# Modulation vectors: from matmuls in the weight stream to multiply-and-sum rows on VectorE

## The chip, the cores and the metric

The kernel runs on one core of a Trainium2 chip. The time is that of the device for one execution, in microseconds, as the median of three runs. Everything is computed in f32; matmuls whose operands are split into a high and a low part run as three products of fp32r operands. DVE is VectorE, ACT is ScalarE, PE is TensorE, POOL is GpSimd and SP is SyncE.

## The reference, cut to what matters

A first block (two kinds of attention, a cross attention, and 16 experts of which every token's gate picks two) is followed by a second block of two layers on 256 latent tokens and 256 context tokens, all of width 1024. The change concerns only the vectors by which the second block scales and shifts:

```
for l in range(2):
    mod   = silu(c)     @ w_mod[l] + b_mod[l]     # 1024 -> 6*1024, for the latents
    mod_c = silu(c_ctx) @ w_mod[l] + b_mod[l]     # the same weights, for the context
    sh1, sc1, ga1, sh2, sc2, ga2 = split(mod, 6);  ...the same of mod_c
    h = rmsnorm(x, g_norm1[l]) * (1 + sc1) + sh1;  ...projections, three mixers
    x = x + ga1 * (y @ w_out[l])
    x = x + ga2 * (relu((rmsnorm(x, g_norm2[l]) * (1 + sc2) + sh2) @ w_up[l])**2 @ w_down[l])
    # the context takes the same path in layer 0; in layer 1 it needs only sh1 and sc1
```

In the first block, ahead of all this:

```
y = sum over e of gate[:, e] * ((silu(t @ w_gate[e]) * (t @ w_up[e])) @ w_down[e])     # e = 0..15
```

## The kernel before, in words

All large weights come as one stream of 446 *pieces* of 128 x 1024 f32 (512 KB), in the order of their use. SP loads piece n into `ring` (four slots) once DVE has done with piece n-4 (L369). ACT rounds it to fp32r (`wh`, L408, `hi_part`), once PE has begun piece n-3. DVE takes the difference (`wl`, L1475, `lo_part`). PE multiplies with both (L876, `mm`, called by `prod` with three matmuls for each 128 x 128 block). Each engine's program is written out by hand, in order; ACT and DVE split a piece three pieces ahead of PE (`AHEAD`). Waits are on semaphores: `w_lo` counts pieces split, `piece_used` counts pieces that PE has begun.

**The expert loop** (`S_MOE`, a hardware loop of 8 turns, 2 experts each). `TURN` lists a turn's 24 pieces: for each expert gate0, gate1, up0, up1, down0, down1, and 12 *mod* pieces in between, two of them between up1 and down0, one between down0 and down1. A gate, up or down piece is 24 matmuls of 128 x 256. DVE multiplies silu of gate by the gating weight (L1750), multiplies up by that (L1755), ACT rounds the result (`hidh`, L617), and DVE takes the difference (`hidl`, L1757). down0 needs `hidl`. A mod piece is 2 x 512 columns of `w_mod` as the moving operand, with both silu vectors, high and low, as the stationary `cparts`; four pieces make one bank of 512 outputs. DVE transposes it (L1737) and adds the parts into `modv` (L1740). After the loop `modv` gets its bias, and `gmod` is made of it, for both layers.

**The MLP of a layer** (two halves; each 16 up pieces as 4 turns of 4, then 16 down pieces as 4 turns of 4). A piece has 24 matmuls of 128 x 512 in layer 0, 5.6 us of PE. In an up turn ACT and DVE make `hh` and `hl` (L830 to L835, L2023) behind each piece, alternating with the split parts. In a down turn two outputs are made, of two pieces each, in two banks. DVE's program for a down turn is `split_turn` (four split parts), then `down_turn`: two additions to `res` (L2051), which release the banks. PE begins output m of a turn when output m of the turn before has been added:

```
with dve.Fori(0, turns) as i:
    split_turn(i, 4, pd, AHEAD, AHEAD + 3)
    down_turn(i)
```

**POOL** issues two loads (the context, and layer 1's small weights `lw` once layer 0 has used its own, L386) and moves rows of the mixers' output.

The functions and names touched are `TURN`, `modulation` (DVE, expert loop), the `mod` branch of PE's loop, `add_to_res`, the bias behind the loop, and the program of POOL.

Of the kernel before, what the change touches and what calls it, by code (L numbers as in the profile page):

```python
# [16 lines left out]
F32 = mybir.dt.float32  # L17
# [10 lines left out]
NF = 8  # L28
# [18 lines left out]
N_MOE = 12 * NE  # L47
# [16 lines left out]
_COLS = [("ones", 128), ("g_mix", 8), ("g_mem", 8), ("eps", 1), ("tiny", 1), ("c", 16), ("b_forget", 1), ("ident", 128),  # L64
# [72 lines left out]
TURN = []  # L137
for _e in range(2):
    for _what in ("gate0", "mod", "gate1", "mod", "up0", "mod", "up1", "mod", "mod", "down0", "mod", "down1"):
        if _what == "mod":  # L140
            _n = [w for w, _, _ in TURN].count("mod")
            TURN.append(("mod", _n // 4, _n % 4))
        else:
            TURN.append((_what[:-1], _e, int(_what[-1])))
N_TURN = len(TURN)

MOD_STEPS = (8, 19, 23)
# [55 lines left out]
def build(nc, w_stream, table_in, small_in, x_in, mem_in, ctx_in, out):  # L203
    with ExitStack() as stack:
# [20 lines left out]
        lw = at("lw", [P, N_LCOLS], take(N_LCOLS))  # L225
        res = at("res", [P, KT, 2 * T], take(KT * 2 * T))
        uh = at("uh", [P, KT, 2 * T], take(KT * 2 * T), F32R)
# [10 lines left out]
        turned = at("turned", [32, 16, 32], rows_at)  # L238
# [4 lines left out]
        cparts = at("cparts", [P, 100], take(104), F32R)  # L243
# [12 lines left out]
        sbt = [at(f"sbt{i}", [P, 4, 512], w0 + 12288 + i * 2048) for i in range(2)]  # L256
        qx = at("qx", [P, KT, T], w0)
# [31 lines left out]
        bank = [stack.enter_context(nc.psum_tensor(f"bank{i}", [P, 512], F32)) for i in range(8)]  # L289
# [88 lines left out]
        @block.gpsimd  # L378
        def _(pool):

            pool.wait_ge(S("u_v"), normed("mem")[1])
            pool.dma_start(res[:, :, CTX], ctx_in).then_inc(S("ctx_in"), 16)

            for l in range(1, NL):
                pool.wait_ge(S("job_full"), JOBS.full(JOBS.number(f"va_{l - 1}", 3)))
                pool.dma_start(lw[:, :], small_in[l]).then_inc(S(f"lw_in{l}"), 16)  # L386

            for l in range(NL):
                cols = lin_cols(l)
                for j in range(2):  # L390
                    pool.wait_ge(S("u_l"), U_AT[f"y_{l}"] + MH + j + 1)
                    for q in range(4):
                        for dst, src in ((uh, yfh), (ul, yfl)):
                            pool.tensor_copy(dst[MD:P, 4 * j + q, cols],
                                             src[32 * q:32 * q + 32, j, cols]).then_inc(S("y_moved"), 1)


        @block.scalar
        def _(act):
# [105 lines left out]
            act.activation(small[:, 64:80], tab("c"), ACT.Exp, scale=-1.0).then_inc(S("c_exp"), 1)  # L505
# [365 lines left out]
        def _(pe):  # L871
# [287 lines left out]
            for j in range(4):  # L1159
                b = claim("moe_y", j)  # L1160
                mm(b[:, :], hidl[:, 0, 0:P], uh[:, 0, :], start=True, stop=False, skip_group_check=True)
            y0 = JOBS.number("moe_y")
            pe.wait_ge(S("gate_in"), NE // 2)
            pe.wait_ge(S("c_parts"), 1)
            with pe.Fori(0, NE // 2) as i:
                for step, (what, e, m) in enumerate(TURN):
                    n = S_MOE + step
                    if what in ("gate", "up"):
                        b = 4 if what == "gate" else 5
                        if what == "gate" and m == 0:  # L1170

                            pe.wait_ge(S("moe_lo"), i * 2 + (e + 1))
                        parts_turn(i, N_TURN, n)
                        for k in range(KT):
                            last = prod(bank[b][:, m * T:(m + 1) * T], n, k, uh[:, k, LAT], ul[:, k, LAT],
                                        k == 0, k == KT - 1)
                        if m == 1:
                            last.then_inc(S(f"moe_{what}"), 1)
                    elif what == "mod":

                        q, b = e, bank[6 + e % 2]
                        if m == 0:
                            pe.wait_ge(S("mod_in"), i * 3 + (2 if q == 2 else 1))
                        parts_turn(i, N_TURN, n)
                        for k in range(2):
                            c = cparts[:, 4 * (2 * m + k):4 * (2 * m + k) + 68]
                            mm(b[0:68, :], c, wh[:, n % RING, k * 512:(k + 1) * 512], start=(m + k == 0), stop=False)
                            last = mm(b[0:68, :], c, wl[:, n % RING, k * 512:(k + 1) * 512], start=False,
                                      stop=(m == 3 and k == 1))
                        if m == 3:  # L1190
                            last.then_inc(S("mod_full"), 1)
# [276 lines left out]
        def _(dve):  # L1468
# [105 lines left out]
            ch.link(ts(small[:, 64:80], small[:, 64:80], 1.0, None, ALU.add))  # L1574
            ch.link(dve.reciprocal(small[:, 64:80], small[:, 64:80]))
            ch.link(tt(small[:, 64:80], small[:, 64:80], tab("c"), ALU.mult))
            ch.link(ts(cparts[:, :], ones[:, 0:100], 0.0, None, ALU.mult))
            silu_c = small[:, 64:80].rearrange("p (k c) -> p k c", k=KT)
            cp = cparts[:, 0:32].rearrange("p (k c) -> p k c", k=KT)
            ch.link(dve.tensor_copy(cp[:, :, 0:2], silu_c))  # L1580
            tt(cp[:, :, 2:4], silu_c, cp[:, :, 0:2].bitcast(F32), ALU.subtract).then_inc(S("c_parts"), 1)
# [25 lines left out]
            for h in range(NF + 2):  # L1607
# [17 lines left out]
                if h >= 2:  # L1625
# [3 lines left out]
                    dve.tensor_copy(heads[r, 4 + g // 2, :], bank[7][r, 0:T]).then_inc(S("sb_out"), 1)  # L1629
                if h == 4:  # L1630
# [13 lines left out]
            def add_to_res(phase, name, first):  # L1644
                for s in range(4):
                    split(first + 2 * s + 1 + AHEAD - (s == 3))
                    b = full(dve, phase, s)
# [7 lines left out]
            add_to_res("out1", "xattn", S_OUT)  # L1655
            norm_tiles("xattn", res, "g_xattn", LAT, LAT)
            split(S_XQ + 7 + AHEAD)
# [10 lines left out]
            add_to_res("xo", "ffn", S_XO)  # L1668
# [59 lines left out]
            dve.memset(modv[:, 0:8], 0.0).then_inc(S("mod_in"), 1)  # L1728
            split(S_MOE + 2)
            dve.wait_ge(S("gate_in"), NE // 2)  # L1730
            with dve.Fori(0, NE // 2) as i:
                ch.loop(i, 2 + 3)

                def modulation(q):

                    dve.wait_ge(S("mod_full"), i * 3 + (q + 1))
                    ch.link(dve.transpose(turned[:, :, :].rearrange("p a b -> p (a b)"), bank[6 + q % 2][0:32, :]))  # L1737
                    for c in range(4):
                        o = modv[32 * c:32 * c + 32, bass.ds(i * 24 + 8 * q, 8)].rearrange("p (t w) -> p t w", w=2)
                        last = tt(o, turned[:, c:16:4, 0:2], turned[:, c:16:4, 2:4], ALU.add)  # L1740
                    last.then_inc(S("mod_in"), 1)
                    dve.wait_ge(S("mod_in"), i * 3 + (q + 2))

                for step, (what, e, m) in enumerate(TURN):
# [15 lines left out]

                    if step in MOD_STEPS:
                        modulation(MOD_STEPS.index(step))
# [11 lines left out]
            ch.link(tt(modv[:, :], modv[:, :], tab("b_mod"), ALU.add))  # L1774
            for l in range(NL):
                for k2 in range(2):
                    c = 2 * (l * 48 + 8 + 24 * k2)
                    ch.link(stt(gmod[:, 2 * l + k2, :], modv[:, c:c + 16], 1.0, tab(f"g{k2 + 1}_{l}"),
                                ALU.add, ALU.mult))

# [26 lines left out]
            for l in range(NL):  # L1807
# [206 lines left out]
                for half, name in enumerate("ab"):  # L2014
                    pu = p0 + N_IN2 + N_OUT2 + half * 32
                    h0 = (2 * l + half) * MC
                    split(pu + AHEAD - 1)
                    with dve.Fori(0, MC // 4) as i:
                        for j in range(4):
# [40 lines left out]
                    with dve.Fori(0, turns) as i:  # L2060
                        split_turn(i, 4, pd, AHEAD, AHEAD + 3)
                        down_turn(i)
# [4 lines left out]
                    lo_at[0] = pd + MC + AHEAD  # L2067
            dve.wait_ge(S("norm_rstd"), NORM["fin2"] + 1)
# [7 lines left out]
def pack(inputs):  # L2076
# [34 lines left out]
    mods = [s for l in range(NL) for s in moving(f["w_mod_2"][l], 0, 6 * D, 2, 512)]  # L2111
    mods = iter(mods)
    for turn in range(NE // 2):
        for what, e, m in TURN:
            if what == "mod":
                slots.append(next(mods))
            elif what == "down":
# [81 lines left out]
    put("c", np.stack([cols_of(f["c_2"][0]), cols_of(f["c_ctx_2"])], 2))  # L2199
# [23 lines left out]
    return {"w_stream": stream, "table": table, "small": small, "x": act_fm(f["x"]), "mem": act_fm(f["mem"]), "ctx": act_fm(f["ctx_2"])}  # L2223
# [14 lines left out]
```

## Time and profile before

| | us |
|---|---|
| time, median of three runs | 1906.58 (1900.94 to 1911.39) |
| span of the profiled execution | 1907.9 |
| PE busy | 1756.0 (92%) |
| DVE busy | 1065.6 (56%) |
| ACT busy | 917.4 (48%) |
| POOL busy | 19.3 (1%) |
| DMA | 242.39 MB, mean 127 GB/s |

The profile is of one execution. The span runs from its first to its last instruction; no other time of that execution is recorded, and the span lies inside the range of the three runs. A matmul's duration is modelled from its start and overlaps its neighbours, so the spacing of starts tells PE's pace. The expert loop lies at about 382 to 758 us, layer 0's MLP at 1111 to 1469 us.

### The profile page before, as it was taken

To read this page: it belongs to the slowest core of one execution; us is meant where nothing else is said; L and a number is where in the kernel's file an instruction comes from. 1 tells how busy PE (TensorE), PEld (TensorE's weight loads), DVE (VectorE), ACT (ScalarE), POOL (GpSimd) and SP (SyncE) were. 2 spreads that over 40 slices of the span, in tenths; PEclk is the share of its full clock that TensorE was granted. 3 is DMA by queue.
4 is the path that set the end of the run, shared out by engine and by line. 5 is a ranking of instruction groups with operands and counts; after the bars stand their busy time and mean duration, and the time that the engine had idled before them with its cause. 6 is when DMAs were issued, how large, how long until landed. Compare 5 with 4: busy or idle time off the path is not lost.

```text
span 1907.9 us, 27992 instructions
## 1 busy us (share of the span) xinstructions
PE 1756.0 (92%) x10050; PEld 1434.1 (75%) x10050; DVE 1065.6 (56%) x1646; ACT 917.4 (48%) x1397; POOL 19.3 (1%) x38
## 2 busy tenths in 40 slices
PE   6999979799999998699899989999998898989997
PEld 6976468788888887477543668888886795579997
DVE  5534364577777778692376453333334955555454
ACT  5534344456666666534456254224422454547462
POOL 0000000000000000000020000000000001000000
PEclk9999689899999999799988989999999999789999
DMA  7632022277778887123000222223222240025552
GB/s 259 203 103 89 0 89 94 95 240 261 267 269 267 269 266 270 36 91 120 15 1 1 75 69 97 96 93 96 91 99 77 89 155 0 1 97 190 173 188 90
DMA packets 68307, 242.39 MB, mean 127 GB/s; under 512 B 7312, under 2 KB 10512, under 8 KB 68112
## 3 DMA queue, kind: packets, MB, share of 16 engines
q1 hardware_dynamic: 67824, 239.71, 37.8%
q0 software_dynamic: 416, 1.77, 0.3%
q8 instruction: 45, 0.74, 0.2%
q14 instruction: 22, 0.18, 0.0%
HBM read 240.40 MB, written 1.05 MB: 127 GB/s over the span
## 4 chain that ended last, share of the span: by engine, by line
PE 72%; DVE 12%; ACT 6%; DMA 5%; issue 4%; DVEq 0%; SPq 0%; ACTq 0%
PE bank L876 71%; DMA ring<-in_w_stream 5%; DVE wl L1475 3%; ACT wh L408 2%; DVE uv L1515 1%; DVE sq L1493 1%; DVE sq L1551 1%; DVE small L1542 1%; PE bank L1034 1%; ACT sq L436 1%; DVE turned L1737 0%; ACT rstd L446 0%; ACT sq L772 0%; DVE eg L1755 0%; ACT rstd L448 0%
## 5 line engine op out<-in xcount | busy, mean ns | idle before, releaser
L1475 DVE TENSOR_TENSOR wl<-ring,wh 128x1024 fp32r<-128x1024 f32 x446 | 538.7, 1224 | 342.9 <-ACT wh L408 331.6
L876 PE MATMUL bank<-uh,wh 128*128 128x256 f32 (+3 forms) x1840 | 589.8, 321 | 43.5 <-DVE ul L1504 21.7
L408 ACT ACTIVATE wh<-ring 128x1024 fp32r<-128x1024 f32 x446 | 465.0, 1054 | 329.3 <-PE bank L876 284.9
L876 PE MATMUL bank<-ul,wh 128*128 128x256 f32 (+3 forms) x1840 | 584.7, 318 | 0.0
L876 PE MATMUL bank<-uh,wl 128*128 128x256 f32 (+3 forms) x1840 | 583.6, 317 | 0.0
L876 PEld LDWEIGHTS bank<-uh,wh 128*128 128x128 f32 (+1 forms) x1840 | 350.7, 191 | 88.4 <-issue 48.0
L876 PEld LDWEIGHTS bank<-ul,wh 128*128 128x128 f32 (+1 forms) x1840 | 351.2, 191 | 28.3
L876 PEld LDWEIGHTS bank<-uh,wl 128*128 128x128 f32 (+1 forms) x1840 | 350.7, 191 | 26.5
L876 PE MATMUL bank<-hh,wh 128*128 128x512 f32 (+1 forms) x512 | 172.7, 337 | 0.8
L876 PE MATMUL bank<-hl,wh 128*128 128x512 f32 (+1 forms) x512 | 172.1, 336 | 0.0
L876 PE MATMUL bank<-hh,wl 128*128 128x512 f32 (+1 forms) x512 | 172.1, 336 | 0.0
L2023 DVE TENSOR_TENSOR hl<-sq,hh 128x512 f32 (+1 forms) x64 | 35.8, 559 | 136.4 <-ACT hh L835 136.4
L876 PEld LDWEIGHTS bank<-hh,wh 128*128 128x128 f32 x512 | 97.2, 190 | 12.0 <-issue 2.0
L876 PEld LDWEIGHTS bank<-hl,wh 128*128 128x128 f32 x512 | 97.2, 190 | 10.0
L876 PEld LDWEIGHTS bank<-hh,wl 128*128 128x128 f32 x512 | 97.2, 190 | 9.9
L830 ACT ACTIVATE sq<-bank 128x512 f32<-128x512 f32 (+1 forms) x64 | 31.3, 489 | 113.9 <-PE bank L876 113.9
L876 PE MATMUL bank<-hidh,wh 128*128 128x256 f32 x256 | 74.9, 292 | 8.4 <-DVE hidl L1757 7.4
L876 PE MATMUL bank<-sq,table 128*128 128x256 f32 (+3 forms) x64 | 34.3, 653 | 51.2 <-DVE sq L1493 40.1
L876 PE MATMUL bank<-wh,cparts 128*68 128x512 f32 x192 | 75.5, 393 | 0.8 <-DVE modv L1740 0.8
L876 PE MATMUL bank<-wl,cparts 128*68 128x512 f32 x192 | 75.5, 393 | 0.0
L876 PE MATMUL bank<-hidh,wl 128*128 128x256 f32 x256 | 72.4, 283 | 0.0
L876 PE MATMUL bank<-hidl,wh 128*128 128x256 f32 x256 | 72.4, 283 | 0.0
(240 smaller groups left out, 2041.1 us busy)
## 6 DMA issues: line engine op xcount, KB each, us to landing
ring<-in_w_stream SPq DMA_DIRECT2D x446, 512.0 KB, 3.9
table<-in_table SPq DMA_DIRECT2D x1, 1849.5 KB, 12.5
res<-in_x SPq DMA_DIRECT2D x4, 256.0 KB, 3.8
res<-in_mem SPq DMA_DIRECT2D x1, 1024.0 KB, 14.7
res<-in_ctx POOLq DMA_DIRECT2D x1, 1024.0 KB, 6.2
out_dram<-res SPq DMA_DIRECT2D x1, 1024.0 KB, 4.8
lw<-in_small SPq DMA_DIRECT2D x1, 704.0 KB, 15.7
lw<-in_small POOLq DMA_DIRECT2D x1, 704.0 KB, 4.3
```

Of the source, the lines that this page charges most:

```text
L408: act.activation(wh[:, s, :], ring[:, s, :], ACT.Copy).then_inc(S("w_hi"), 1)
L436: act.activation(dst, src, ACT.Square).then_inc(S("norm_sq"), 1)
L830: act.activation(r, bank[(b0 + j) % 4][:, 0:n], ACT.Relu).then_inc(S("job_emptied_act"), 1)
L876: ins = pe.matmul(*operands, **flags)
L1034: last = pe.transpose(bank[6][:, to * P:(to + 1) * P], prob[i % 2][:, j * P:(j + 1) * P], ident)
L1475: tt(wl[:, s, :], ring[:, s, :], wh[:, s, :].bitcast(F32), ALU.subtract).then_inc(S("w_lo"), 1)
L1493: tt(sq[0:p, 3, 0:n], sq[0:p, 3, 0:n], sq[0:p, t % 2, 0:n], ALU.add).then_inc(S("norm_add"), 1)
L1515: last = stt(o, src, g, r, ALU.mult, ALU.mult)
L1542: dve.tensor_reduce(smv(i, 0, 0, g), b, AX_X, ALU.max, negate=True).then_inc(S("sm_max"), 1)
L1551: last = ts(p, p, smv(i, 1, k), None, ALU.mult)
L2023: tt(hl[:, d, 0:n].rearrange("p a b -> p (a b)"), sq[:, 2 + j % 2, 0:n], hh[:, d, 0:n].rearrange("p a b -> p (a b)").bitcast(F32), ALU.sub ...
```

## The change

The modulation weights leave the stream: 350 pieces remain, and a turn of the expert loop has 12. They come instead as 96 tiles of 128 x 1024, output along the partitions and input along the row (`mod_stream`), loaded by POOL. silu(c) and silu(c_ctx) are computed as [16, 128], written to DRAM, and read back as rows of 1024 that stand on all 128 partitions. DVE then makes each column of `modv` with one `tensor_tensor_reduce`: multiply a tile by a row and sum, one for c (`mod_last`, in place) and one for c_ctx (`dot`, product to a spare place).

Layer 0's 48 tiles (two sums each) are all made in the expert loop, six a turn: `MOD_SB`, `MOD_OUT`, `MOD_XQ` and `MOD_XO` (tiles made in earlier stages) are 0. Two buffers, in columns of `uh` that lie free, alternate. Layer 1's 48 tiles (two sums for 16 of them, one for the other 32) are made in layer 0's MLP by `late_mods`, three tiles in each of its 16 turns; tiles A and C of a call share a buffer, which was layer 0's `lw`. So layer 1's `lw` is loaded when the last tile has been used.

```diff
-N_MOE = 12 * NE
+N_MOE = 6 * NE
...
+TURN = [(_what, _e, _m) for _e in range(2) for _what in ("gate", "up", "down") for _m in range(2)]
+MOD_SB, MOD_OUT, MOD_XQ, MOD_XO, MOD_TURN = 0, 0, 0, 0, 6
+MOD_ORDER = [(0, t) for t in range(N_MOD)]
+for _r in range(16):
+    MOD_ORDER += [(1, _r), (1, 16 + 2 * _r), (1, 17 + 2 * _r)]
+MOD_SLOT = [g % 2 for g in range(N_MOD)] + [0, 1, 0] * 16
...
 @block.gpsimd
+            pool.dma_start(c_rows, c_work[:, 0, :]).then_inc(S("c_out"), 16)
+            def mod_loads(l):
...
+                for g in range(l * N_MOD, (l + 1) * N_MOD):
+                    before = [f for f in range(l * N_MOD, g) if MOD_SLOT[f] == MOD_SLOT[g]]
+                    if before:
+                        pool.wait_ge(S("mod_used"), before[-1] + 1)
...
+                    pool.dma_start(mod_w[l][MOD_SLOT[g]], src).then_inc(S(f"mod_in{MOD_SLOT[g]}"), 16)
+            pool.wait_ge(S("job_full"), JOBS.full(JOBS.number("xkv", 7)))
+            mod_loads(0)
...
+                    pool.wait_ge(S("job_full"), JOBS.full(JOBS.number(f"out_{l}", 0)))
+                    mod_loads(l + 1)
+                    pool.wait_ge(S("mod_used"), (l + 2) * N_MOD)
+                    pool.dma_start(lw[:, :], small_in[l + 1]).then_inc(S(f"lw_in{l + 1}"), 16)
...
 @block.tensor (expert loop: the branch for "mod" is gone)
-                        for k in range(2):
-                            mm(b[0:68, :], c, wh[:, n % RING, k * 512:(k + 1) * 512], start=(m + k == 0), stop=False)
-                            last = mm(b[0:68, :], c, wl[:, n % RING, k * 512:(k + 1) * 512], start=False,
...
 @block.vector (expert loop)
-                    if step in MOD_STEPS:
-                        modulation(MOD_STEPS.index(step))
+                def mod_turn(t):
+                    g = MOD_MOE + t
+                    k = MOD_SLOT[g]
+                    dve.wait_ge(S(f"mod_in{k}"), i * (16 * MOD_TURN // 2) + 16 * (g // 2 + 1))
+                    if g:
+                        dve.wait_ge(S("mod_used"), i * MOD_TURN + g)
+                    dot(0, k, 1, macc[:, 2 * t + 1:2 * t + 2], spent[:, :, :])
+                    ins = mod_last(0, k, 0, macc[:, 2 * t:2 * t + 1])
+                    ins.then_inc(S("mod_used"), 1)
...
+                    if what in ("gate", "down") and (what, m) != ("gate", 1):
+                        mod_turn(3 * e + ("gate", "down").index(what) + m)
+                dve.wait_ge(S("mod_used"), i * MOD_TURN + (MOD_MOE + MOD_TURN))
+                ch.link(dve.tensor_copy(modv[:, bass.ds(i * (2 * MOD_TURN) + 2 * MOD_MOE, 2 * MOD_TURN)], macc[:, :]))
...
 (layer 0's MLP)
+                    def late_mods(r0, i):
...
+                        dve.wait_ge(S("mod_in0"), i * 32 + (16 * (N_MOD // 2) + 32 * r0 + 16))
+                        dot(1, 0, 1, macc[:, 1:2], spent_to)
+                        mod_last(1, 0, 0, macc[:, 0:1]).then_inc(S("mod_used"), 1)
+                        dve.wait_ge(S("mod_in1"), i * 16 + (16 * (N_MOD // 2) + 16 * r0 + 16))
+                        mod_last(1, 1, 0, macc[:, 2:3]).then_inc(S("mod_used"), 1)
+                        dve.wait_ge(S("mod_in0"), i * 32 + (16 * (N_MOD // 2) + 32 * r0 + 32))
+                        mod_last(1, 0, 0, macc[:, 3:4]).then_inc(S("mod_used"), 1)
+                        dve.wait_ge(S("mod_used"), i * 3 + (r + 3))
...
                     with dve.Fori(0, MC // 4) as i:
+                        if l == 0:
+                            late_mods(8 * half, i)
                         for j in range(4):
                             split_turn(i, 4, pu, j + AHEAD, j + AHEAD)
...
                     with dve.Fori(0, turns) as i:
                         split_turn(i, 4, pd, AHEAD, AHEAD + 3)
+                        if l == 0:
+                            late_mods(8 * half + 4, i)
                         down_turn(i)
...
+                if l == 0:
+                    mod_bias(1)
```

The waits left out of the diff are those on the copies of the c rows (`mod_c_in`) and on the two small copies at the end of `late_mods` (`macc_out`). The bias and `gmod` of layer 0 are made behind the expert loop, those of layer 1 behind layer 0's MLP.

## Rows read from the trace of the kernel before

**Rows 1.** The page's chain of waits, shares of the span by engine and by line.

```profile
PE 72%; DVE 12%; ACT 6%; DMA 5%; issue 4%; DVEq 0%; SPq 0%; ACTq 0%
PE bank L876 71%; DMA ring<-in_w_stream 5%; DVE wl L1475 3%; ACT wh L408 2%; DVE uv L1515 1%; DVE sq L1493 1%; DVE sq L1551 1%; DVE small L1542 1%; PE bank L1034 1%; ACT sq L436 1%; DVE turned L1737 0%; ACT rstd L446 0%; ACT sq L772 0%; DVE eg L1755 0%; ACT rstd L448 0%
```

**Rows 2.** Busy time by window: us, each engine with instructions, clock, DMA share, GB/s.

```profile
396.00:758.00 362.00, 352.75 (x2572) 314.25 (x2571) 280.47 (x361) 225.32 (x231) 0.00 (x0) 1.00 0.79 266
1111.20:1469.00 357.80, 355.02 (x1536) 289.55 (x1536) 128.85 (x163) 129.43 (x179) 0.00 (x0) 1.00 0.28 94
```

**Rows 3.** Timeline of PE in one turn of the expert loop: start us, us, instruction.

```profile
478.93 0.39 PE L876 MATMUL bank<-wh,cparts 128*68 128x512 f32 x1
479.86 0.28 PE L876 MATMUL bank<-uh,wh 128*128 128x256 f32 x1
490.09 0.28 PE L876 MATMUL bank<-uh,wl 128*128 128x256 f32 x1
492.62 0.38 PE L876 MATMUL bank<-hidh,wh 128*128 128x256 f32 x1 [0.39 <-DVE hidl L1757]
```

**Rows 4.** Groups of DVE and ACT instructions by form: busy us, mean ns.

```profile
L1475 DVE TENSOR_TENSOR wl<-ring,wh 128x1024 fp32r<-128x1024 f32 x446 | 538.7, 1224 | 342.9 <-ACT wh L408 331.6 <-DVE sq L2033 0.4
L2023 DVE TENSOR_TENSOR hl<-sq,hh 128x512 f32 x32 | 22.1, 692 | 110.3 <-ACT hh L835 110.3
L1616 DVE SCALAR_TENSOR_TENSOR sbt<-table,sbt 128x512 f32<-128x512 f32 x8 | 5.5, 692 | 0.3
L1844 DVE TENSOR_TENSOR_SCAN rows_buf<-rows_buf 4x512 f32<-4x512 f32 x4 | 4.8, 1212 | 0.1
L1750 DVE TENSOR_TENSOR eg<-eg,gates 128x256 f32<-128x256 f32 x32 | 12.2, 422 | 9.8 <-ACT eg L614 9.7
L1548 DVE RECIPROCAL small<-small 128x1 f32<-128x1 f32 x16 | 2.6, 163 | 13.5 <-ACT sq L478 13.5
L408 ACT ACTIVATE wh<-ring 128x1024 fp32r<-128x1024 f32 x446 | 465.0, 1054 | 329.3 <-PE bank L876 284.9
```

**Rows 5.** Timeline of DVE and ACT at the same place.

```profile
490.41 0.69 DVE L1755 TENSOR_TENSOR eg<-bank,eg 128x512 f32<-128x512 f32 x1
491.13 0.63 ACT L617 ACTIVATE hidh<-eg 128x512 fp32r<-128x512 f32 x1 [2.25 <-DVE eg L1755]
491.80 0.69 DVE L1757 TENSOR_TENSOR hidl<-eg,hidh 128x512 fp32r<-128x512 f32 x1 [0.70 <-ACT hidh L617]
```

**Rows 6.** DMA issues, 396 to 758 us: KB each, median us to landing.

```profile
ring<-in_w_stream SPq DMA_DIRECT2D x184, 512.0 KB, 4.5
```

**Rows 7.** DMA issues of the whole run, the two on POOL's queue.

```profile
res<-in_ctx POOLq DMA_DIRECT2D x1, 1024.0 KB, 6.2
lw<-in_small POOLq DMA_DIRECT2D x1, 704.0 KB, 4.3
```

**Rows 8.** Timeline of PE behind gaps, in brackets the gap.

```profile
248.23 1.13 PE L876 MATMUL bank<-sq,table 128*128 128x256 f32 x4 [1.91 <-DVE sq L1493]
353.35 2.07 PE L876 MATMUL bank<-sq,table 128*128 128x256 f32 x4 [2.18 <-DVE sq L1493]
1063.93 0.79 PE L876 MATMUL bank<-uh,wh 128*128 128x512 f32 x1 [4.32 <-DVE ul L1504]
1064.53 0.63 PE L876 MATMUL bank<-ul,wh 128*128 128x512 f32 x1
1070.07 0.40 PE L876 MATMUL bank<-uh,wl 128*128 128x512 f32 x1
```

**Rows 9.** Timeline of DVE in layer 0's MLP, one up piece, then a down turn.

```profile
1193.37 0.69 DVE L2023 TENSOR_TENSOR hl<-sq,hh 128x512 f32 x1 [3.54 <-ACT hh L835]
1220.21 1.23 DVE L1475 TENSOR_TENSOR wl<-ring,wh 128x1024 fp32r<-128x1024 f32 x1 [4.21 <-ACT wh L408]
1221.36 0.87 DVE L2051 SCALAR_TENSOR_TENSOR res<-bank,modv,res 128x256 f32 x2
1224.55 0.88 DVE L2051 SCALAR_TENSOR_TENSOR res<-bank,modv,res 128x256 f32 x2 [2.32 <-PE bank L876]
```

More of the change, by code:

```diff
@@ L242, in build @@
         gmod = at("gmod", [P, 2 * NL, 16], take(64))
-        cparts = at("cparts", [P, 100], take(104), F32R)
+        macc = at("macc", [P, 2 * MOD_TURN], take(16))
         gcol = at("gcol", [P, 2, 4, MH], take(32))
@@ L504, in _ @@
             round_tiles("mix", LAT)
-            act.activation(small[:, 64:80], tab("c"), ACT.Exp, scale=-1.0).then_inc(S("c_exp"), 1)
+            act.activation(c_work[:, 0, :], tab("c16", 16), ACT.Exp, scale=-1.0).then_inc(S("c_exp"), 1)
             for s in range(8):
@@ L1160, in _ @@
                 b = claim("moe_y", j)
-                mm(b[:, :], hidl[:, 0, 0:P], uh[:, 0, :], start=True, stop=False, skip_group_check=True)
+                for k in range(2):
+                    mm(b[:, k * T:(k + 1) * T], hidl[:, 0, 0:P], uh[:, k, LAT], start=(k == 0), stop=False,
+                       skip_group_check=True)
             y0 = JOBS.number("moe_y")
             pe.wait_ge(S("gate_in"), NE // 2)
-            pe.wait_ge(S("c_parts"), 1)
             with pe.Fori(0, NE // 2) as i:
@@ L1653, in add_to_res @@
                 split(first + 7 + AHEAD)
-            add_to_res("out1", "xattn", S_OUT)
+            add_to_res("out1", "xattn", S_OUT, MOD_OUT)
             norm_tiles("xattn", res, "g_xattn", LAT, LAT)
-            split(S_XQ + 7 + AHEAD)
+            for s in range(4):
+                split(S_XQ + 2 * s + 1 + AHEAD)
+                if s < MOD_XQ:
+                    mod_tiles(1, spent[:, :, :])
             a = UNIT0["xat"]
@@ L1731, in _ @@
             with dve.Fori(0, NE // 2) as i:
[L1732 to L1742, printed above, removed]
+                ch.loop(i, 2 + 1)
+                def mod_turn(t):
+                    g = MOD_MOE + t
+                    k = MOD_SLOT[g]
+                    dve.wait_ge(S(f"mod_in{k}"), i * (16 * MOD_TURN // 2) + 16 * (g // 2 + 1))
+                    if g:
+                        dve.wait_ge(S("mod_used"), i * MOD_TURN + g)
+                    dot(0, k, 1, macc[:, 2 * t + 1:2 * t + 2], spent[:, :, :])
+                    ins = mod_last(0, k, 0, macc[:, 2 * t:2 * t + 1])
+                    ins.then_inc(S("mod_used"), 1)
+                    return ins
                 for step, (what, e, m) in enumerate(TURN):
@@ L1773, in _, with mod_bias @@
             add_square("fin1", 3, P, 512)
-            ch.link(tt(modv[:, :], modv[:, :], tab("b_mod"), ALU.add))
-            for l in range(NL):
+            def mod_bias(l):
+                m = modv[:, 2 * N_MOD * l:2 * N_MOD * (l + 1)]
+                ch.link(tt(m, m, tab("b_mod")[:, 2 * N_MOD * l:2 * N_MOD * (l + 1)], ALU.add))
                 for k2 in range(2):
@@ L1779, in _ @@
                                 ALU.add, ALU.mult))
+            mod_bias(0)
             dve.wait_ge(S("norm_rstd"), NORM["fin1"] + 1)
@@ L2110, in pack @@
     slots += placed([(0, f["w_router_group"][0]), (4, f["w_router_expert"][0])])
-    mods = [s for l in range(NL) for s in moving(f["w_mod_2"][l], 0, 6 * D, 2, 512)]
-    mods = iter(mods)
     for turn in range(NE // 2):
         for what, e, m in TURN:
-            if what == "mod":
-                slots.append(next(mods))
-            elif what == "down":
+            if what == "down":
                 slots.append(f["w_exp_down"][0, 2 * turn + e][m * P:(m + 1) * P, :])
```

113 lines of the change are left out of this document (72 added, 41 removed).

## The prediction

> **What bounds the kernel now.** I read the chain of waits first, then the windows, then the timelines of the two loops that the change touches. The chain is PE for 72% of the span, 71% in the one line through which every matmul goes [rows 1]. In the expert loop (eight turns of 24 pieces, about 47 us each) PE is busy 352.75 of 362 us at full clock, DVE 280.5, ACT 225, the DMA engines 0.79 of the time; in layer 0's MLP PE is busy 355 of 358 us, DVE only 129 [rows 2]. So PE work taken away is worth its whole length as long as the other engines follow, and DVE has much room in the MLP and little in the expert loop. The profile gives 1907.9 us as the span of its execution; the three runs have a median of 1906.6, so I sum against the span and take off 1.3 us.
>
> **The expert loop: what goes.** A modulation piece is four matmuls and takes PE 0.93 us (478.93 to 479.86, [rows 3]). 96 pieces go: 96 x 0.93 = 89.3 us. Their split parts on ACT and DVE go too (96 x 1.05, 96 x 1.22 [rows 4]), and their 24 transposes with 96 small adds.
>
> **What those pieces covered.** Two of the twelve stand between up1 and down0 of each expert. The down product needs hidl: PE's last up matmul begins at 490.09, then come DVE 0.69, ACT 0.63, DVE 0.69, and PE takes down0 up at 492.62 [rows 3, 5]. That is 2.41 us behind the slot in which the next matmul could have begun (0.12 us after 490.09). Of it 1.86 us were modulation work. It now becomes idle time: 16 experts x 1.86 = 29.8 us given back. 89.3 - 29.8 = 59.5 us stay.
>
> **What a multiply-and-sum costs.** The trace has none on DVE. Nearest below: a two-input f32 instruction of the same 128x1024 form, 1.224 us. Nearest above: the scan, which carries a value from element to element, 1.212 us for 512 elements against 0.692 for a plain instruction of 512; at its slope of 2 ns an element 1024 would take about 2.24 us. I take X = 1.30: the first, plus half of a smallest DVE instruction (0.163) for writing the sum out [rows 4]. The three-operand form with both tensors in SBUF (L1616) takes 0.692 us, just what the plain one (L2023) takes, so two SBUF sources alone halve nothing [rows 4].
>
> The Trainium skill speaks on both sides here. "Vector Engine (DVE) Microarchitecture Reference", section "Points that are easy to get wrong", says that this instruction family runs at half throughput with two sources in SBUF that aren't bf16, because no read port is left for the accumulator. The trace disagrees for the form without a sum (L1616, 0.692 us), and no row shows one with a sum. By that page X would be about 2.2 us and the result the half-rate rival below. "DVE: opcode table, instruction layouts, handler registers and perf-mode slots", section "Datapath and trigger behaviour", says that a stage that reads its own last result loses no cycle and that only the scan's program does; by that the 1.30 holds.
>
> **DVE in the expert loop.** For one expert DVE has six split parts (7.34), the gate products (0.84), and three tiles of two multiply-and-sums (6X); with some 0.7 us of semaphore gaps 8.9 + 6X = 16.7 us, in one string from the split part that follows down0's start to the wait for up1's end. (hidl and the product before it stand outside the string.) PE takes from down0's start to up1's end six pieces of 24 matmuls at 0.12, 17.3 us; less the 1.2 us that ACT's part takes first [rows 4], 16.1 are there. DVE is late by 0.6 us. Queued behind the waiting DVE is the product of up and gate, and PE waits for that.
>
> **The clock.** The new idle gap of PE is 2.25 us (end of the last up matmul to 492.62), 2.9 with DVE's lateness. After a gap of 1.91 us four matmuls of a norm took 1.13 us, after one of 2.18 they took 2.07, so the clock had fallen to 1.2 GHz. After 4.32 us matmuls of 512 columns came every 0.426 us (13 from 1064.53 to 1070.07) against a full-clock spacing of 0.233 (a fourth of the modulation piece's 0.93, [rows 3]): over the 6.1 us from 1063.93 to 1070.07 some 2.7 us are lost [rows 8]. A fall can begin late and end early, so I take 2.0 us a fall, and 8 falls in 10 gaps. A slower PE also gives DVE its 0.6 us. Per expert 0.8 x 2.0 + 0.2 x 0.6 = 1.7, x 16 = 27 us. Bounds: 0 (no gap does it) and 16 x 2.7 = 43. **Sum of the expert loop: -59.5 + 27 = -32 us.** Its 48 new tile loads (POOL's queue) have about 5 us between the release of a buffer and the next use of it; a 512 KB piece lands in 4.5 us there [rows 6], so they just fit; if not, the rival below. DMA bytes fall by a quarter (192 pieces before, 96 and 48 tiles after) while the time falls by less than a tenth.
>
> **Layer 1's vectors, in layer 0's MLP.** Each of its 16 turns gets one late_mods: two sums on tile A, one on B, one on C, two copies. C shares A's buffer, so its load starts only after A's second sum (2X = 2.6 us). POOL's queue landed 704 KB in 4.3 us and 1024 KB in 6.2 [rows 7]; on that line 512 KB take 3.2, the loaded SP queue took 4.5, and I take 3.6. So L = 2.6 + 0.1 + 3.6 (B's sum hides in it) + 1.3 + 0.5 for copies and waits = 8.1 us. Bounds: 2.45 + 0.1 + 3.1 + 1.2 + 0.5 = 7.4 and 4.5 + 0.1 + 4.5 + 2.2 + 0.6 = 11.9.
>
> In the eight *up* turns this hides: DVE idles 3.54 us ahead of each hl [rows 9], 14.2 us a turn, and when late_mods begins three split pieces lie ready, 16.8 us of PE (357.8 us for 64 pieces [rows 2]); L and one split part are 9.3 us. At the upper bound of L they are 13.1, still within it. Only the first one, right behind the norm, costs about 0.5.
>
> In the eight *down* turns it doesn't. DVE splits the turn's four pieces (the last 1220.21 to 1221.44), and then late_mods comes **ahead of** the two additions to res that free the banks. Down uses two banks, so PE's next turn needs the first addition, which ended at 1222.23. PE was at the turn's end at 1224.5 (the second addition waited for that until 1224.55 [rows 9]): 2.3 us of cover. Now the first addition ends at 1221.44 + 8.1 + 0.9 + 0.05 = 1230.5, and PE stands still for 6.0 us. 8 x 6.0 = 48 us, with the last turn's delay going straight into the norm. Each of seven restarts is at half clock for some us: 7 x 2.0 = 14. **Sum of the MLP: +62.5 us** (bounds 8 x 5.3 = 42 and 8 x 9.8 + 19 = 97).
>
> **The rest.** Five fewer small instructions early on; c's trip through DRAM and the first two tiles hide before the expert loop; one sum more at its end (+0.7); layer 1's small weights load at the MLP's end, some 90 us ahead of use; mod_bias(1) runs while PE does the norm. Together +1. **Total: -32 + 62.5 + 1 = +31: span 1939, time 1938 us.**
>
> **Rivals.**
> - *Half rate* (X = 2.24). The string is 8.9 + 13.4 = 22.3 against 16.1, +6.2 us an expert: -59.5 + 99 = +40; L = 10.9, stall 8.8: 8 x 8.8 + 14 = +84. 2032 us. For it the scan's slope, against it L1616. 8%.
> - *Tile loads late in the expert loop.* The tiles are cut into runs of 1 KB, with the DMA engines at 0.79. If they land in 6.5 us rather than 4.5, DVE and so hidl come 1.5 us later, 16 times: +24, 1962 us. 11%.
> - *Everything in the expert loop is kept, no change.* X = 1.22 and the clock holds over its gaps: -57; the MLP as forecast: +61. 1912 us. For it the 1.91 us gap, against it the 2.18. 14%.
> - *Faster: the clock holds over both kinds of gap.* Then -57 in the expert loop, and with POOL's load at 3.1 us only 8 x 5.3 = 42 in the MLP: 1893 us. It decides from the point where a gap of 5 to 6 us no longer lowers the clock; the rows after 4.32 us speak against it. 9%.
> - The forecast (1917 to 1955 alone): 58%.
>
> The change does what it says; I see no way in which the sums would not be taken.
>
> **Chances.** 0.5% (9.5 us) is about what a measurement of this kernel can tell from no change. Faster: the fourth rival, 9%. Same: the third, 14%. Slower: 58 + 11 + 8 = 77%. The range 1902 to 1985 takes in the first three kinds and leaves out half rate and the faster case, 17%, with a little at the ends.
>
> **What would show it.** Right: no matmul with cparts; a turn near 43 us; PE's wait for hidl 2.3 to 3 us, half clock behind most of them; multiply-and-sums at 1.25 to 1.35 us; in the down turns of layer 0 a PE wait for res of about 6 us, eight times; in each late_mods DVE waiting some 2.4 us for tile C; nothing new in the up turns. Wrong: sums above 2 us; the clock at 1.00 throughout the loop; PE waits in the MLP under 3 us, which would mean that I misplaced the bank wait.

## The result and the profile after

The changed kernel takes 1925.34 us (median of 4 runs, 1917.44 to 1927.68); the kernel before, on the same chip, 1903.76 (4 runs, 1899.11 to 1911.39). The ratio is 1.0106, with a 95% interval of 1.0071 to 1.0141: slower by about 20 us (14 to 27). 31 were forecast. The profiled execution has a span of 1921.8 us against 1907.9, 13.9 more. Line numbers in this section are those of the changed kernel: L916 is every matmul of a product, L1503 the split on DVE, L1611 and L1616 the multiply-and-sums. `pair` is the changed kernel's name for PSUM, two banks together. In the experiments' traces the lines can lie a few further on or back.

The page, its chain and its groups (columns: busy us and mean ns of one; idle time before, and what ended it):

```profile
span 1921.8 us, 26693 instructions
PE 1688.9 (88%) x9670; PEld 1399.5 (73%) x9670; DVE 1111.8 (58%) x1788; ACT 822.2 (43%) x1301; POOL 83.5 (4%) x139
...
PE 77%; DVE 11%; ACT 5%; issue 4%; DMA 2%; DVEq 0%; SPq 0%; ACTq 0%
...
L1503 DVE TENSOR_TENSOR wl<-ring,wh 128x1024 fp32r<-128x1024 f32 x350 | 427.0, 1224 | 344.3 <-ACT wh L448 334.3
...
L916 PE MATMUL pair<-hh,wh 128*128 128x512 f32 (+1 forms) x512 | 178.5, 349 | 39.9 <-DVE res L2137 39.1
...
L916 PE MATMUL pair<-hidh,wh 128*128 128x256 f32 x256 | 81.2, 317 | 35.9 <-DVE hidl L1816 35.9
...
L1616 DVE CUSTOM_DVE_ANT_0 mod_w<-mod_w,mod_c 128x1024 f32<-128x1024 f32 x48 | 57.5, 1222 | 46.9 <-DMA mod_w<-in_mods 46.9
...
uh_f<-in_mods POOLq DMA_DIRECT2D x48, 512.0 KB, 4.3
mod_w<-in_mods POOLq DMA_DIRECT2D x48, 512.0 KB, 3.8
```

Three groups of waits are new or have grown: PE's 35.9 us for hidl in the expert loop (7.4 before), its 39.1 for res in the MLP (45.9 with those that other groups of matmuls have; 0.2 before), and DVE's own 46.9 us for mod_w. The windows, one for each of the two places, answer to [rows 2] (columns: PE, PEld, DVE, ACT, POOL busy, granted clock, DMA share, GB/s):

```profile
380.00:700.00 320.00, 284.06 (x2242) 280.87 (x2240) 252.40 (x351) 134.79 (x141) 34.44 (x46) 0.95 0.68 230
1057.30:1481.50 424.20, 369.00 (x1536) 298.93 (x1536) 207.04 (x324) 129.27 (x179) 24.70 (x47) 0.93 0.41 138
```

The full clock of [rows 2] is gone in both. The turn's seam in the expert loop, PE's timeline (start, duration, in brackets the idle time before and what ended it), answering to [rows 3]:

```profile
549.62 0.28 PE L916 MATMUL pair<-uh,wl 128*128 128x256 f32 x1
552.14 0.58 PE L916 MATMUL pair<-hidh,wh 128*128 128x256 f32 x1 [2.25 <-DVE hidl L1816]
552.52 0.41 PE L916 MATMUL pair<-hidl,wh 128*128 128x256 f32 x1
552.73 0.41 PE L916 MATMUL pair<-hidh,wl 128*128 128x256 f32 x1
...
555.28 0.28 PE L916 MATMUL pair<-hidh,wl 128*128 128x256 f32 x1
555.40 0.28 PE L916 MATMUL pair<-hidh,wh 128*128 128x256 f32 x1
```

and DVE's timeline beside it, answering to [rows 5]:

```profile
548.32 1.23 DVE L1503 TENSOR_TENSOR wl<-ring,wh 128x1024 fp32r<-128x1024 f32 x1 [0.46 <-ACT wh L448]
549.93 0.69 DVE L1814 TENSOR_TENSOR eg<-pair,eg 128x512 f32<-128x512 f32 x1 [0.39 <-PE pair L916]
551.32 0.69 DVE L1816 TENSOR_TENSOR hidl<-eg,hidh 128x512 fp32r<-128x512 f32 x1 [0.70 <-ACT hidh L657]
```

DVE was ready 0.39 us before PE's last up matmul let it go on: DVE waits for PE here, and PE isn't held up by a backlog of DVE's. After the gap matmuls come every 0.21 us instead of 0.12 until 555.3, then at full clock again.

A down turn of layer 0's MLP, the timeline of DVE and then that of PE; the first answers to [rows 9]:

```profile
1165.64 1.23 DVE L1503 TENSOR_TENSOR wl<-ring,wh 128x1024 fp32r<-128x1024 f32 x1 [4.21 <-ACT wh L448]
1166.78 1.23 DVE L1611 CUSTOM_DVE_ANT_0 pair<-mod_w,mod_c 128x1024 f32<-128x1024 f32 x1
...
1169.07 1.22 DVE L1616 CUSTOM_DVE_ANT_0 mod_w<-mod_w,mod_c 128x1024 f32<-128x1024 f32 x1
1170.21 0.08 DVE L1616 DVE_READ_ACCUMULATOR2_ANT macc<- 128x1 f32 x1
1173.32 1.23 DVE L1616 CUSTOM_DVE_ANT_0 mod_w<-mod_w,mod_c 128x1024 f32<-128x1024 f32 x1 [3.02 <-DMA mod_w<-in_mods]
...
1175.30 1.66 DVE L2137 SCALAR_TENSOR_TENSOR res<-pair,modv,res 128x256 f32 x4 [0.28 <-DVE modv L2096]
```

```profile
1169.33 0.39 PE L916 MATMUL pair<-hh,wl 128*128 128x512 f32 x1
1176.32 0.79 PE L916 MATMUL pair<-hh,wh 128*128 128x512 f32 x1 [6.60 <-DVE res L2137]
1176.90 0.63 PE L916 MATMUL pair<-hl,wh 128*128 128x512 f32 x1
```

The string of work from 1166.78 to the additions at 1175.30 is 8.52 us, 3.02 of it the wait for tile C (8.1 and 2.4 were forecast); PE stands still for 6.60, then restarts at half clock.

The two traces side by side, in us. The moments in brackets are the start or end of a matmul at the seam, before and after:

| stretch | before | after | difference |
|---|---|---|---|
| up to the expert loop's stage | 370.36 | 364.48 | -5.9 |
| to the loop's last matmul (758.68, 702.44) | 388.32 | 337.96 | -50.4 |
| to layer 0's MLP (1111.23, 1057.29) | 352.55 | 354.85 | +2.3 |
| to the norm behind it (1469.09, 1481.52) | 357.86 | 424.23 | +66.4 |
| the rest of the span | 438.8 | 440.3 | +1.5 |

### The profile page after: what moved, and what is told of

It reads as the page before. It is cut to its first block, busy times and chain, and to the rows that moved or that the text cites. A ratio compares the mean times of both kernels' runs of the same rounds, so it can differ in the third digit from the quotient of the medians.

```text
span 1921.8 us, 26693 instructions
## 1 busy us (share of the span) xinstructions
PE 1688.9 (88%) x9670; PEld 1399.5 (73%) x9670; DVE 1111.8 (58%) x1788; ACT 822.2 (43%) x1301; POOL 83.5 (4%) x139
## 4 chain that ended last, share of the span: by engine, by line
PE 77%; DVE 11%; ACT 5%; issue 4%; DMA 2%; DVEq 0%; SPq 0%; ACTq 0%
PE pair L916 77%; DMA mod_w<-in_mods 2%; ACT wh L448 1%; DVE uv L1543 1%; DVE wl L1503 1%; DVE sq L1521 1%; PE pair L1074 1%; DVE hidl L1816 1%; DVE eg L1814 1%; DVE sq L1579 1%; DVE small L1570 1%; DVE mod_w L1616 1%; ACT hidh L657 1%; ACT sq L476 1%; DVE pair L1611 1%
## 5 line engine op out<-in xcount | busy, mean ns | idle before, releaser
L916 PE MATMUL pair<-uh,wh 128*128 128x256 f32 (+3 forms) x1840 | 587.5, 319 | 50.8 <-DVE ul L1532 21.7
L1503 DVE TENSOR_TENSOR wl<-ring,wh 128x1024 fp32r<-128x1024 f32 x350 | 427.0, 1224 | 344.3 <-ACT wh L448 334.3
L916 PE MATMUL pair<-ul,wh 128*128 128x256 f32 (+3 forms) x1840 | 580.9, 316 | 0.0
L916 PE MATMUL pair<-uh,wl 128*128 128x256 f32 (+3 forms) x1840 | 580.8, 316 | 0.0
L916 PEld LDWEIGHTS pair<-uh,wh 128*128 128x128 f32 (+1 forms) x1840 | 349.5, 190 | 89.4 <-issue 54.3
L916 PEld LDWEIGHTS pair<-ul,wh 128*128 128x128 f32 (+1 forms) x1840 | 349.4, 190 | 25.8
L916 PEld LDWEIGHTS pair<-uh,wl 128*128 128x128 f32 (+1 forms) x1840 | 349.0, 190 | 26.0
L916 PE MATMUL pair<-hh,wh 128*128 128x512 f32 (+1 forms) x512 | 178.5, 349 | 39.9 <-DVE res L2137 39.1
L916 PE MATMUL pair<-hl,wh 128*128 128x512 f32 (+1 forms) x512 | 176.3, 344 | 0.0
L916 PE MATMUL pair<-hh,wl 128*128 128x512 f32 (+1 forms) x512 | 176.0, 344 | 0.0
L916 PEld LDWEIGHTS pair<-hh,wh 128*128 128x128 f32 x512 | 100.1, 195 | 54.4 <-issue 43.6
L916 PE MATMUL pair<-hidh,wh 128*128 128x256 f32 x256 | 81.2, 317 | 35.9 <-DVE hidl L1816 35.9
L916 PEld LDWEIGHTS pair<-hl,wh 128*128 128x128 f32 x512 | 100.2, 196 | 10.7
L916 PEld LDWEIGHTS pair<-hh,wl 128*128 128x128 f32 x512 | 99.7, 195 | 11.3
L1616 DVE CUSTOM_DVE_ANT_0 mod_w<-mod_w,mod_c 128x1024 f32<-128x1024 f32 x48 | 57.5, 1222 | 46.9 <-DMA mod_w<-in_mods 46.9
L916 PEld LDWEIGHTS pair<-hidh,wh 128*128 128x128 f32 x256 | 56.0, 219 | 39.1 <-issue 39.1
L916 PE MATMUL pair<-sq,table 128*128 128x256 f32 (+3 forms) x64 | 34.2, 651 | 56.6 <-DVE sq L1521 39.9
L916 PE MATMUL pair<-hidl,wh 128*128 128x256 f32 x256 | 79.3, 310 | 0.0
L916 PE MATMUL pair<-hidh,wl 128*128 128x256 f32 x256 | 78.8, 308 | 0.0
```

The source lines that it names most:

```text
L916: ins = pe.matmul(*operands, **flags)
L1503: tt(wl[:, s, :], ring[:, s, :], wh[:, s, :].bitcast(F32), ALU.subtract).then_inc(S("w_lo"), 1)
L1616: return dve.tensor_tensor_reduce(out=mod_w[l][k], in0=mod_w[l][k], in1=mod_c[l][which], scale=1.0, scalar=0.0, op0=ALU.mult, op1=ALU.add, ...
```

## The experiments

Each ratio is to the kernel before, run on the same chip with it; the changed kernel stands at 1.0106. Differences in us are between medians taken beside runs of the kernel before whose medians were 1903.8 to 1906.2, so they are good to some 2 us and no better than the intervals. "Loop" is the stretch from the stage's begin to its last matmul as in the table (337.96 us in the changed kernel). "MLP" is here from layer 0's first MLP matmul to layer 1's first one behind the norm (431.21 in the changed kernel).

### The late sums behind the additions

```diff
-                        if l == 0:
-                            late_mods(8 * half + 4, i)
                         down_turn(i)
+                        if l == 0:
+                            late_mods(8 * half + 4, i)
```

> In layer 0's down turns the three late multiply-and-sums stand behind VectorE's four additions into res instead of ahead of them. Theory (the additions come late because the 8.1 to 8.5 us string is ahead of them): TensorE's seven waits of about 6.5 us for res and the 11 us of half clock behind them go, up to 8 us come back where the last turn's string stands ahead of the norm (8.83 us in the changed kernel, 2.84 before it), and what stays covered by other idle time is worth nothing: 55 to 62 us less than the changed kernel, about 1867 us, ratio to the kernel before 0.978 to 0.984. Rival (the loss is VectorE's or the transfers' total load in this stretch, not the order): the same work in another order gives less than 15 us back, 1910 or more.

Measured: 1866.79 us, ratio 0.9796 (0.9764 to 0.9828), 58.5 us under the changed kernel. PE's waits, in us, times, longest:

```profile
PE pair L916 <- DVE hidl L1816: 36.0, 16, 2.2
PE pair L916 <- DVE ul L1534: 23.4, 4, 11.0
...
PE pair L916 <- DVE wl L1503: 11.2, 5, 6.5
```

The waits for res fell from 45.9 us to 0.2, with the same sums and loads in the same turns (four sums on three tiles in each). The order was the cause, not the amount of work. The MLP is 376.19 us, 55.0 less. Two waits took their place: one of 6.5 us for a weight's low part, ahead of the fourth piece of the second half's first up turn, where the string of the last down turn and that of the next up turn stand back to back, and one of 11.0 behind the norm (4.9 in the changed kernel).

### No wait for tile C

```diff
+                    if l and (g - N_MOD) % 3 == 2:
+                        continue
...
-                        dve.wait_ge(S("mod_in0"), i * 32 + (16 * (N_MOD // 2) + 32 * r0 + 32))
-                        mod_last(1, 0, 0, macc[:, 3:4]).then_inc(S("mod_used"), 1)
+                        dot(1, 1, 0, macc[:, 3:4], pair[3][:, :]).then_inc(S("mod_used"), 1)
```

> Layer 1's third weight tile of each row is not loaded; its sum reads the second tile's data instead, so those columns of layer 1's modulation are wrong, and no wait for a load stands inside the string of sums. Theory (the string is 3 sums, 3.0 us of waiting for tile C, the copies and four additions, and TensorE waits for what of it exceeds its cover): the string is 3.0 us shorter, TensorE's seven waits go from 6.5 to 3.5 us and the one at the norm by 3 too, 24 us less, about 1901 us, ratio 0.997 to 1.000, with about the same half clock behind the waits. Rival (the wait for tile C overlaps something that ends as late): waits stay at 6.5 us, time about 1924.

Measured: 1890.85 us, ratio 0.9907 (0.9872 to 0.9942), 34 under the changed kernel and 10 below what was expected. PE's waits:

```profile
PE pair L918 <- DVE res L2138: 24.7, 8, 3.6
PE pair L918 <- DVE sq L2144: 7.3, 2, 5.8
```

The waits for res are 3.5 us each, 3.0 shorter, and the norm's is 3.0 shorter (5.8 against 8.8): 24 us, as expected, and the mechanism is shown. The MLP is 28.0 us shorter. The 4 us beyond the waits, and the 6 by which the medians differ beyond that, aren't traced to a cause.

### Layer 1's sums left out

```diff
                     def late_mods(r0, i):
+                        return
...
-                    mod_loads(l + 1)
-                    pool.wait_ge(S("mod_used"), (l + 2) * N_MOD)
```

> Layer 1's sums and loads are left out; its modulation vectors hold only the bias. Theory: all of the MLP's price (66 us by the two traces) goes and nothing else moves, about 1858 us, ratio 0.974 to 0.979; the up turns are as they were, so that what this run has ahead of the run with the sums behind the additions is only the last turn's string ahead of the norm, under 10 us. Rival (the up turns pay as well, by VectorE or the loads' traffic, hidden in the clock): over 15 us ahead of that run, 1850 or less.

Measured: 1845.93 us, ratio 0.9707 (0.9671 to 0.9743), 21 under the run with the sums behind the additions. By the letter this is the rival's number. The traces say otherwise. At full clock the first 64 matmuls of an up turn (the second of the first half, say) take 14.65 us here and 14.65 in the changed kernel, which has a string of sums in it: the up turns pay nothing, but for one wait of 0.8 us in the first of them. In the MLP this kernel (361.29 us) is 14.9 ahead of the one with the sums last, and 12.6 of that are the two waits above, 6.5 and 6.1 longer than here. I had missed the first, where two strings meet. The spans differ by 23.8 us; 6.7 of them come before any sum of layer 1, in code that both have (last section), and 2.2 behind this stretch.

### Three sums per tile in the expert loop

```diff
+                    dot(0, k, 1, macc[:, 12:13], spent[:, :, :]).then_inc(S("mod_more"), 1)
+                    dve.wait_ge(S("mod_more"), i * MOD_TURN + (t + 1))
                     dot(0, k, 1, macc[:, 2 * t + 1:2 * t + 2], spent[:, :, :])
```

> In the expert loop each weight tile has three multiply-and-sums instead of two (the extra one's result is thrown away): 1.15 to 1.3 us more VectorE work in each of 96 places, some 7 us more per turn of 42 us, in which VectorE was busy 79%. Theory of the prediction (VectorE is near the point where it comes late; its string between up 1 and the next expert's gate decides): TensorE's wait for hidl grows by 1 to 3 us per expert, 16 to 45 us in all, 1941 to 1970. Rival (VectorE still has slack where it matters): the wait stays at 2.25 us and the time within 6 us of the changed kernel's 1925, which is ratio 1.008 to 1.014.

Measured: 1951.96 us, ratio 1.0239 (1.0193 to 1.0284). PE's waits, and then DVE's timeline at an up turn's end:

```profile
PE pair L916 <- DVE hidl L1818: 56.5, 16, 4.3
```

```profile
563.85 2.36 DVE L1503 TENSOR_TENSOR wl<-ring,wh 128x1024 fp32r<-128x1024 f32 x2
566.12 0.68 DVE L1816 TENSOR_TENSOR eg<-pair,eg 128x512 f32<-128x512 f32 x1
```

The product of up and gate (L1816) now follows the split parts with no wait for PE: DVE is late. It costs 56.5 - 35.9 = 20.6 us of waits, 1.3 an expert. The loop is 34.4 us longer; nearly all of the other 13.8 us is half clock, which now follows all 16 waits and lasts up to 27 matmuls instead of 16. So the prediction's string is real, and its limit in this loop lies between two and three sums a tile.

### One sum per tile

```diff
-                    dot(0, k, 1, macc[:, 2 * t + 1:2 * t + 2], spent[:, :, :])
                     ins = mod_last(0, k, 0, macc[:, 2 * t:2 * t + 1])
```

> In the expert loop each weight tile has one multiply-and-sum instead of two; layer 0's modulation of the context columns is left out (bias only). Theory (VectorE is not late in this loop: all 16 waits for hidl are 2.25 us to the digit, which is the chain over ScalarE and VectorE behind up 1): the waits stay at 2.25 us, the time within 5 us of 1925, ratio 1.008 to 1.013. Rival (the term of the prediction by which VectorE comes 0.6 us late at each expert, 10 us with its share of clock): waits of 1.6 to 1.9 us and about 1912.

Measured: 1921.1 us, ratio 1.0088 (1.0057 to 1.0119). PE's wait for hidl:

```profile
PE pair L916 <- DVE hidl L1816: 36.0, 16, 2.2
```

The loop takes 338.05 us against 337.96. Half of the loop's sums, 48 x 1.145 = 55 us of DVE time, are worth nothing here; all 16 waits for hidl are as they were.

### The gap filled

```diff
                         if m == 0:
+                            for k in range(16):
+                                mm(bank[6][:, 0:T], uh[:, 0, T:T + P], uh[:, k % 8, LAT], start=True, stop=True)
                             pe.wait_ge(S("moe_lo"), i * 2 + (e + 2))
```

> In the changed kernel TensorE does 16 matmuls of 128 by 256 into an unused bank where it waits for hidl at down 0 (results thrown away); the 2.25 us are then filled. Theory (the clock falls because TensorE stands still for 2.25 us; 10 of 16 such gaps are followed by half clock, 13.4 us in all): the loop's granted clock goes from 0.93 to 1.00 and 10 to 16 us come back, 1910 to 1915, ratio 1.003 to 1.006. Rival (the clock falls for another reason, the loop's denser matmuls for one): clock still 0.93 to 0.95 and time within 4 us of 1925; the filler's own length beyond the gap costs under 0.5 us each time.

Measured: 1906.51 us, ratio 1.0008 (0.9987 to 1.0029), 19 under the changed kernel and 3 below what was expected. The loop's window:

```profile
380.00:690.00 310.00, 304.60 (x2536) 301.43 (x2535) 254.54 (x355) 139.10 (x143) 34.45 (x46) 1.00 0.70 238
```

Nothing useful was added and nothing moved, the matmuls are denser than before, and the clock is 1.00 throughout; the loop is 323.45 us, 14.5 less. So the standstill of 2.25 us lowers the clock, and 14.5 us were its price. The lengths of the experts in the changed kernel's trace say the same: from down 0 to the next down 0, 19.57 us where the clock held and 20.93 to 21.07 where it fell, 1.36 to 1.50 us a fall and 13.1 for nine of the ten; the tenth stands behind the last down 0. (The 13.4 us of the expectation were counted by the spacing of the matmuls, without each restart's first.)

### The loop's parts in another order

```diff
-TURN = [(_what, _e, _m) for _e in range(2) for _what in ("gate", "up", "down") for _m in range(2)]
+TURN = [("gate", 0, 0), ("gate", 0, 1), ("up", 0, 0), ("up", 0, 1), ("gate", 1, 0), ("down", 0, 0),
+        ("gate", 1, 1), ("up", 1, 0), ("up", 1, 1), ("down", 0, 1), ("down", 1, 0), ("down", 1, 1)]
+MOD_AT = (0, 4, 5, 9, 10, 11)
...
-        hidh = at("hidh", [P, 2, T], w0 + 4608, F32R)
+        hidh = at("hidh", [P, 4, T], w0 + 4608, F32R)
```

> The expert loop alone is reordered: the next expert's first gate part ahead of this one's down 0, and its second gate part and ups ahead of down 1, with doubled buffers for the hidden values. Theory: the 16 gaps of 2.25 us close (36 us), and with them the 13 us of half clock; where expert 1's downs follow its ups at the turn's end one gap of 2.25 us per turn stays partly, for only down 0 of the first expert lies between: 35 to 49 us less than 1925, 1876 to 1890, ratio 0.986 to 0.993. Rival (VectorE's work or the ring sets the pace): under 15 us gained, and TensorE waits for weight pieces in their place.

Measured: 1875.16 us, ratio 0.9846 (0.9808 to 0.9885), 50 under the changed kernel. The window of the loop, and PE's wait for hidl:

```profile
380.00:640.00 260.00, 254.35 (x2133) 252.95 (x2132) 236.31 (x332) 126.91 (x134) 32.93 (x44) 1.00 0.77 266
```

```profile
PE pair L918 <- DVE hidl L1821: 5.7, 7, 1.2
```

The loop is 291.08 us, 46.9 less: 35.9 us of waits have become 5.7, and the clock holds, which by the run above is worth 14.5. DVE is now busy 236.31 of 260 us, and still doesn't set the pace. (For this order PE's wait ahead of the second expert's gate was moved from hidl to the silu of the first gate; the diff leaves that out.)

### Both, and the sums spread over the up turns

The last two runs join the edits. The first has the new loop and the late sums behind the additions.

> Two edits on the changed kernel: the late sums behind the additions in layer 0's down turns, and the expert loop in the order gate 0, up 0, the next expert's gate ahead of this one's down, so that VectorE's and ScalarE's work on the hidden values lies beside matmuls. Theory: about 58 us from the first; from the second the 16 waits of 2.25 us (36 us) and the 13 us of half clock behind them, less a few: 1925 - 58 - 45 = about 1822 us, ratio 0.955 to 0.962. Rival (VectorE or the ring of weights sets the loop's pace once the gaps are gone; its busy share there was 79%): the second edit gives under 15 us, 1855 or more.

Measured: 1818.68 us, ratio 0.9573 (0.9528 to 0.9618). The gains add up: 58.5 + 50.2 = 108.7 from the two alone, 106.7 together.

The second has the new loop, no sums in the down turns, and two rows in each up turn, tile C a piece behind the others:

```diff
                         for j in range(4):
+                            if l == 0:
+                                late_mods(8 * half + j // 2, i, j % 2)
...
-                        if l == 0:
-                            late_mods(8 * half + 4, i)
                         down_turn(i)
```

> The expert loop in the new order, and all of layer 1's sums in layer 0's up turns: two rows of three tiles per turn, the first two tiles' sums ahead of the split of one piece and the third's ahead of the next piece's, so that its load has some 5 us to land; the down turns have none. Theory (sums cost nothing wherever VectorE's string between two things that TensorE waits for stays under its cover; an up turn has 16.8 us of VectorE work in 22 us, a string of 3.5 us at most): the 6.5 us wait for a weight piece after the first down turns, the 6.1 us ahead of the norm and their clock go as well, 14 to 21 us less than with the sums behind the additions, 1798 to 1806 us, ratio 0.943 to 0.950. Rival (twice the sums in an up turn put VectorE behind TensorE there): waits for hl or wl of 1 to 3 us per turn in 8 turns, 1815 to 1835.

Measured: 1811.96 us, ratio 0.9506 (0.9486 to 0.9527): the fastest, though 6 us above what was expected. PE's waits for weights' low parts and for hidl:

```profile
PE pair L918 <- DVE wl L1508: 7.3, 10, 1.7
...
PE pair L918 <- DVE hidl L1821: 6.1, 7, 1.5
```

The MLP is 366.44 us, 9.8 under that with the sums last and 5.2 over the one without sums. The 6.5 and 6.1 us are gone, as the theory had it; in part the rival's waits came in their place, seven for weights' low parts in the MLP, 0.4 to 0.7 us each and 3.3 in all. DVE still waits 1.1 to 2.2 us for its tiles there.

## Why the prediction was right, and where it was off

- **What goes, less what it covered** (-59.5 us): -64.7. An expert took 23.61 us before (from 397.15 to 751.37, 15 experts) and takes 19.57 after wherever the clock held. The pieces were sized well: 6 x 0.93 - 1.86 = 3.72 us an expert by the forecast, and 23.31 - 19.57 = 3.74 where the kernel before had no further wait. The missing 5 us are waits of the kernel before that went with the pieces, and that the one turn I had read doesn't show: the gap for hidl was 0.39 there but up to 0.72 elsewhere (7.4 us for 16, 1.1 more than 16 x 0.39), PE waited once for modv (0.8), and in seven turns the start of down 1 came 0.53 us behind the matmul before it and not 0.23 (2.1 in all). The new gap came to 2.25 us, the number forecast.
- **What a sum costs** (1.30 us, between 1.22 and 2.24): 1.22, and the next instruction begins 1.145 us behind it. The read of the sum (0.08 to 0.14 us) lies beside it. All 160 sums take 1.22 to 1.23 us, each with two f32 sources in SBUF, so the half-rate rival is refuted. The section "Points that are easy to get wrong" of "Vector Engine (DVE) Microarchitecture Reference" in the Trainium skill halves the throughput of the form `S2S2D2_STT` with two such sources; the prediction's estimate from it was about 2.2 us, and the trace doesn't agree. The trace names the sums CUSTOM_DVE_ANT, so whether the page means them too isn't shown. The prediction's other sentence on the skill says a little more than its section: "Datapath and trigger behaviour" of "DVE: opcode table, instruction layouts, handler registers and perf-mode slots" in the Trainium skill names the scan's program as one that runs at half throughput, not as the only one.
- **DVE late by 0.6 us**: this did not happen. This is the step that failed outright: the price of 1.30 us for each sum made the string 16.7 us, and with 6 x 1.145 it is 8.9 + 6.9 = 15.8 against the 16.1 that were there, which fits the 0.39 us for which DVE waited. The run with one sum shows that nothing was late. By the same count three sums make 19.2, 3.1 too many, less the 1.8 us an expert that PE then loses to half clock (28 us in all): 1.3 late, as measured. So the string itself was sized well.
- **The clock in the loop** (27 us): mis-sized, 14.5. It fell behind 10 of 16 gaps (8 in 10 were assumed), each fall cost 1.4 to 1.5 us, not 2.0, and the 0.2 x 0.6 for DVE fell away. I had priced a fall near the loss behind the 4.32 us gap (2.7; by the rows' own starts it is 2.9); behind 2.25 us the full clock is back within some 3 us. This and the first point are why the loop gave 50 us and not 32.
- **Tile loads late in the loop**: DVE waited for none; they land in 4.3 us. Nor were the tiles cut into runs of 1 KB: POOL's queue moved 23.00 MB in 6318 packets from 400 to 700 us, over 3.5 KB each.
- **The MLP** (+62.5 us): +66.4. PE's seven waits were 6.43 to 6.60 us and the one ahead of the norm 6.0 longer than before, 51.6 against 48; the string L was 8.5 against 8.1, the sums shorter and tile C's load later (4.2 us from the release of its buffer to its sum, 3.6 assumed). The seven restarts lost 14.2 us over the first 64 matmuls of their turns (16.29 us against 14.51 in one, 16.67 in another), against 14. The up turns cost 0.8 us, 0.5 forecast. Moving the string and shortening it by 3 us gave back the waits that they should; leaving it out gave back the whole, and showed the wait that moving it had made.
- **The rest** (+1 us): -2.1, from stretches whose code hardly differs; what made it isn't shown.

The sum went from +31 to +14 in the spans (+20 by the ratio of the runs). The expert loop accounts for 18 us of that; the misses of the MLP (+3.9) and of the rest (-3.1) nearly cancel, which is luck. The sign held because the MLP's term, which carried it, rested on one instruction order that could be read from the code and from one row of 2.3 us cover.

## What to carry to other kernels

Work moved to an engine with idle time costs what it adds to the string between two things that the bound engine waits for: the same four sums cost 6.5 us ahead of an addition that frees a bank and nothing in an up turn or, mostly, behind that addition. Work taken off the bound engine may have been a cover; look what stood in the gap before counting it as gained, and put other useful work there (here the next expert's gate: 47 us). A gap of 2 us in a busy TensorE stretch is priced with its half-clock tail, which here was 1.4 to 1.5 us more, behind 10 of 16 gaps.

## What was not expected of the hardware

TensorE's clock after the same idle times differs between executions in code that is the same. This stretch has 116 matmuls, in the run with the sums last and in the run without layer 1's sums, both before any edit takes effect:

```profile
201.00:244.00 43.00, 39.94 (x116) 20.78 (x116) 15.80 (x29) 14.35 (x24) 0.00 (x0) 0.73 0.00 0
```

```profile
201.00:237.00 36.00, 32.57 (x116) 17.77 (x116) 15.59 (x29) 14.52 (x25) 0.00 (x0) 0.91 0.00 0
```

7 us lie between them, and the granted clock is what differs. A comparison of single executions to better than that needs the stretches laid side by side.

Matmuls of 512 columns in the up turns come 0.233 us apart in the kernel before and 0.229 in the run without layer 1's sums, in the second half both at a granted clock of 1.00; in the changed kernel the first half of the MLP has the shorter and the second half the longer one. It is worth some 3 us in the MLP. What sets it stays open.

Idle TensorE time before down0 was 2.25 us at all 16 places, yet the clock fell behind 10 of them, never sparing two in a row; with one sum per tile it also fell behind 10, with others spared. What decides it at one gap is open.
